# Block kernel: four more feed-forward column tiles by plain products, and one modulation sum moved

### What is the reference?

```python
def swiglu(h, w_in, w_out):
    g, u = jnp.split(h @ w_in, 2, axis=-1)
    return (jax.nn.silu(g) * u) @ w_out
...
        ml = (jax.nn.silu(c) @ w_mod[i] + b_mod[i])[:, None, :]
...
        sh1, sc1, gt1, sh2, sc2, gt2 = jnp.split(ml, 6, axis=-1)
...
        xl = xl + gt1 * rms_norm(yl, g_mix_post[i])
        fl = swiglu(rms_norm(xl, g_ffn_pre[i]) * (1.0 + sc2) + sh2, w_ffn_in[i], w_ffn_out[i])
        xl = xl + gt2 * rms_norm(fl, g_ffn_post[i])
```

### What does the change do?

`QUICK` goes from 4 to 8: in the first half tiles 4 to 7 are done in plain form instead of quick form, and 14 tiles stay quick. Modulation part 11 leaves the query and key projections: its weight rows are loaded and summed at the first plain tiles of the feed-forward, its sum and its turn on TensorE follow tiles 5 and 6, and its sum lies in a buffer of the norms instead of one of its own. GpSimd no longer waits for it at the start of layer 1's attention. Around the norms before the feed-forward, VectorE, ScalarE and GpSimd do the same steps in another order, and 10 of 15 `keep_busy` matmuls go. Splits of the four transposed sums of activations are spread over more tiles. In the quick tiles VectorE's `quick_low` for the next tile comes ahead of two sums. The output product's token tiles take the PSUM banks in another order in both halves. Where "..." stands, buffers of part 11 are given their new places.

```diff
@@ -51,7 +51,7 @@
 PARTS = HALF // P
-QUICK = 4
+QUICK = 8
 QN = [(0, j) for j in range(QUICK, FH)] + [(1, j) for j in range(FH)]
@@ -197,13 +197,12 @@
     steps |= {("fo0L", KT + i): [64 + 2 * i, 65 + 2 * i] for i in range(12)}
-    steps |= {("qk1", 5 + i): [88 + i] for i in range(KT)}
+    steps |= {(("fi1L", 0), j): [86 + 2 * j, 87 + 2 * j] for j in range(1, 5)}
     loads = {("fi0", j - 1): steps["fi0", j] for j in range(2, 11 + KT) if ("fi0", j) in steps}
     loads |= {("fo0L", i): [57 + i] for i in range(1, KT - 1)}
     loads["fo0L", 0] = [56, 57]
     loads |= {("fo0L", KT - 1 + i): [64 + 2 * i, 65 + 2 * i] for i in range(12)}
-    loads["qk1", 4] = [88, 89, 90]
-    loads |= {("qk1", 5 + i): [91 + i] for i in range(5)}
+    loads |= {(("fi1L", 0), j): steps[("fi1L", 0), j + 1] for j in range(4)}
     steps["v0"] = list(range(2 * KT, 3 * KT))
...
@@ -635,6 +632,8 @@
                     eng.wait_ge(s_used, NT + HID_JOB)
+                if m == 91:
+                    eng.wait_ge(pre_lo, LOW["ffn1L"] + LT)
             elif mod_free(m):
@@ -660,7 +659,7 @@
                 return full_flat[:, TOK:]
-            return gate_b[:, b % 2, 0:256] if b < 3 else mod_row0[:, b % 2, :] if b < 11 else mod_row[:, 0, :]
+            return gate_b[:, b % 2, 0:256] if b < 3 else (mod_row0 if b < 11 else mod_row)[:, b % 2, :]
 
@@ -707,7 +706,7 @@
             elif pair:
-                eng.wait_ge(pre_tr, PRE["ffn1L"] + LT)
+                eng.wait_ge(mod_summed, 8)
             else:
@@ -970,9 +969,9 @@
             if name == ("fo1L", 0):
-                return (2, 6, 4, 0)[i]
+                return (4, 6, 2, 0)[i]
             return {"out0L": (4, 6, 0, 2), "out0C": (4, 6), "v1L": (4, 6, 0, 2), "v1C": (4, 6), "fo0L": (0, 4, 2, 6),
-                    "fo0C": (0, 4)}.get(name, (4, 0, 6, 2) if name[0] == "fo1L" else (0, 2, 4, 6))[i]
+                    "fo0C": (0, 4)}.get(name, (4, 6, 0, 2) if name[0] == "fo1L" else (0, 2, 4, 6))[i]
 
@@ -1199,7 +1198,6 @@
                     pool.wait_ge(rel_in, 16 * 32)
-                    pool.wait_ge(mod_turned, 12)
                 for x in range(2):
@@ -1218,9 +1216,9 @@
             pre("ffn1L", 1)
+            feed(sp(("fi1L", 0)))
             post("out1L", 3)
             pre("ffn1L", 2)
-            feed(sp(("fi1L", 0)))
             pre("ffn1L", 3)
@@ -1761,10 +1759,6 @@
                     act.activation(c_k[:, i - KT, SEQ:], ps(bank + 1, 0, CTX), ACT.Copy).then_inc(fe1_act, 1)
-                for m in late_loads.get(("qk1", i), ()):
-                    mod_load(act, m)
-                if i == 12:
-                    mod_copy(11)
             def layer1_values(name, tiles, n):
@@ -1809,17 +1803,18 @@
             square_sum(1)
-            pre_high("ffn1L", 0, L_TILES)
+            pre_high("ffn1L", 0, L_TILES, whole=False)
+            feed(sp(("fi1L", 0)))
             post_square("out1L", 3, KT)
             square_sum(2)
-            feed(sp(("fi1L", 0)))
+            pre_round("ffn1L", 0, L_TILES)
             pre_high("ffn1L", 1, L_TILES)
             square_sum(3)
             feed(sp(("fi1L", 0)) + 1)
             pre_high("ffn1L", 2, L_TILES)
             pre_high("ffn1L", 3, L_TILES)
-            ffn_in(("fi1L", 0), QUICK, SEQ, {0: lambda: (quick_t_high(1, 0), quick_t_high(2, 1)),
-                                             1: lambda: (quick_t_high(3, 2), quick_t_high(4, 3))},
+            ffn_in(("fi1L", 0), QUICK, SEQ, {1: lambda: quick_t_high(1, 0), 2: lambda: quick_t_high(2, 1),
+                                             5: lambda: (quick_t_high(3, 2), mod_copy(11)), 6: lambda: quick_t_high(4, 3)},
                    {QUICK - 1: lambda: quick_high(0, 0)})
@@ -1925,7 +1920,7 @@
                 free |= {b: (s_used, NT + HID_JOB) for b in range(7, 11)}
-                free |= {11: (mod_turned, 11)}
+                free |= {11: (pre_tr, PRE["ffn1L"] + LT)}
                 for m in late_steps.get(at, ()):
@@ -2028,16 +2023,16 @@
                             quick_sum(dve, n + 1, "s3")
-                        if j in hooks:
-                            hooks[j]()
                         dve.wait_ge(w_used, ring_no[s + 2 * j] + 1)
                         dve.wait_ge(fp_copied, Q_COPIED + 2 * n + 2)
                         dve.tensor_tensor(quad[:, 0:QW], quick_ps(quick_banks(n)[0]), q_two, ALU.add).then_inc(f_11, 1)
                         if j + 1 < FH:
+                            quick_low(n + 1, 0)
                             quick_sum(dve, n + 1, "s2")
                             quick_sum(dve, n + 1, "s4")
-                            quick_low(n + 1, 0)
                         feed(s + 2 * j + 2)
+                    if j in hooks:
+                        hooks[j]()
 
@@ -2604,9 +2599,6 @@
 
-            for i in range(5, 5 + KT):
-                add_rows(("qk1", i))
-            modulation(11)
             for i in range(KT // 2, KT):
@@ -2643,28 +2635,28 @@
             pre_scale("ffn1L", 1, L_TILES)
-            pre_low("ffn1L", 0, L_TILES)
             gated(3)
             pre_modulate("ffn1L", 1, L_TILES)
+            pre_low("ffn1L", 0, L_TILES)
+            joined(3)
             pre_scale("ffn1L", 2, L_TILES)
-            joined(3)
             pre_low("ffn1L", 1, L_TILES)
+            pre_scale("ffn1L", 3, L_TILES)
             pre_modulate("ffn1L", 2, L_TILES)
-            pre_scale("ffn1L", 3, L_TILES)
             feed(sp(("fi1L", 0)) + 1)
             pre_low("ffn1L", 2, L_TILES)
             pre_modulate("ffn1L", 3, L_TILES)
             pre_low("ffn1L", 3, L_TILES)
-            ffn_in(("fi1L", 0), QUICK, SEQ, {0: quick_t_sums, 1: lambda: (quick_t_low(1, 0), quick_t_low(2, 1)),
-                                             2: lambda: (quick_t_low(3, 2), quick_t_low(4, 3))},
-                   {QUICK - 1: lambda: quick_first(0)})
+            ffn_in(("fi1L", 0), QUICK, SEQ, {0: quick_t_sums, 1: lambda: quick_t_low(1, 0), 2: lambda: quick_t_low(2, 1),
+                                             5: lambda: quick_t_low(3, 2), 6: lambda: quick_t_low(4, 3)},
+                   {QUICK - 1: lambda: (modulation(11), quick_first(0))})
             quick_in(0, QUICK, {})
             for j in range(QUICK, FH):
                 hid_low(0, j)
             quick_first(FH - QUICK)
             take_half(("fo1L", 0), FH)
-            quick_in(1, 0, {FH - 1: lambda: [hid_low(1, j) for j in range(2)]})
-            for j in range(2, FH):
+            quick_in(1, 0, {FH - 1: lambda: [hid_low(1, j) for j in range(4)]})
+            for j in range(4, FH):
                 hid_low(1, j)
@@ -3446,10 +3438,6 @@
                     pre_turn("mix1", C_TILES)
-                if i == 11:
-                    modulation_sum(11)
-                if i == 13:
-                    modulation_columns(11)
             tm_product("v1L", KT, h_act, L_TILES, two_halves("v1L"), before=claim_tile("v1L"))
@@ -3482,11 +3470,10 @@
             claim(4, 5)
-            keep_busy(4, 10)
+            keep_busy(4, 5)
             norm_turn(2)
-            claim(0)
-            keep_busy(0, 5)
-            ffn_in(("fi1L", 0), QUICK, 0, SEQ, {QUICK - 1: lambda: gate_turn(3)}, "ffn1L", lambda: norm_turn(3))
+            ffn_in(("fi1L", 0), QUICK, 0, SEQ, {5: lambda: modulation_sum(11), 6: lambda: modulation_columns(11),
+                                                QUICK - 1: lambda: gate_turn(3)}, "ffn1L", lambda: norm_turn(3))
             quick_in(0, QUICK, {})
```

More of the change, by code:

```diff
@@ L409, in build @@
             silu_g = sb("silu_g", [P, 2, SEQ], scope=s1)
-            with ExitStack() as s2:
-                mod_sum1 = sb("mod_sum1", [P, D], scope=s2)
             s13_hi = sb("s13_hi", [P, UNIT], F32R, scope=s1)
@@ L589, in mod_slot @@
                 return m - 3 * KT + 2 if m < 3 * KT + 6 else MOD_RING + (m - 3 * KT - 6) % 4
-            return MOD_SPARE + m % (2 if m < MOD_LATE + 2 * KT else MOD_HOLD if m < 11 * KT else MOD_HOLD - 1)
+            return MOD_SPARE + m % (2 if m < MOD_LATE + 2 * KT else MOD_HOLD)
         def mod_place(m):
@@ L598, in mod_place @@
                     return mod_raw0[:, n - MOD_SPARE, :]
-                return mod_raw[:, n - MOD_SPARE, :]
+                return mod_raw[:, n - MOD_SPARE, :] if n < MOD_SPARE + MOD_HOLD - 1 else full_flat
             return mod_early[:, n, :] if n < MOD_RING else \
@@ L627, in sum_place @@
                 return mod_sum0[:, lane if b == 7 else b - 6, :]
-            return xs[:, lane, :] if b < 7 else mod_sum1[:]
+            return xs[:, lane, :]
         def mod_load(eng, m):
```

### What did one profiled run look like?

The page is one execution under the profiler, slowest core; times in us unless marked ns, Lnnn a source line. Parts: engine busy times, 40 slices in busy tenths (PEclk is TensorE's granted clock), DMA queues, the critical chain, the costliest instruction groups (busy, mean ns, idle before and its releaser), DMA issues.

```text
span 1626.7 us, 27464 instructions
## 1 busy us (share of the span) xinstructions
PE 1581.5 (97%) x10334; PEld 1384.1 (85%) x10334; DVE 1042.4 (64%) x1710; ACT 738.1 (45%) x1401; POOL 333.7 (21%) x277
## 2 busy tenths in 40 slices
PE   6999999999899999998999999999999999999998
PEld 4878887778899999997887788888888899889986
DVE  5955567718988878867787533017872788258843
ACT  4342226737544444433336442237873645235632
POOL 2311233034000000000002044233433410420042
PEclk9999999999999999999999999999999999999999
DMA  9843211023154344337893539324012233323332
GB/s 356 276 130 82 50 27 53 2 78 91 50 169 128 114 141 142 121 139 247 320 321 131 168 114 243 86 78 130 16 53 77 73 97 109 125 80 106 108 113 76
DMA packets 176371, 204.21 MB, mean 126 GB/s; under 512 B 16664, under 2 KB 138864, under 8 KB 175856
## 3 DMA queue, kind: packets, MB, share of 16 engines
q1 hardware_dynamic: 162232, 156.62, 31.0%
q10 hardware_dynamic: 14008, 45.83, 8.7%
HBM read 187.97 MB, written 12.88 MB: 123 GB/s over the span
## 4 chain that ended last, share of the span: by engine, by line
PE 86%; DVE 5%; ACT 3%; issue 2%; DMA 1%; POOL 1%; SPq 0%; DVEq 0%; ACTq 0%; POOLq 0%
PE ps L2789 26%; PE ps L3347 18%; PE ps L2742 13%; PE ps L2966 11%; PE ps L3159 3%; PE ps L3102 3%; PE ps L3065 3%; PE ps L3022 2%; PE ps L2898 1%; PE ps L3043 1%; PE ps L2859 1%; PE ps L2771 1%; DMA mod_early<-in_w_mod 1%; DVE prob L2060 1%; ACT junk L1251 1%
## 5 line engine op out<-in xcount | busy, mean ns | idle before, releaser
L676 POOL TENSOR_TENSOR w_lo<-w_raw,w_hi 128x1024 fp32r<-128x1024 f32 (+2 forms) x88 | 219.9, 2501 | 642.2 <-ACT w_hi L1264 642.0
L1264 ACT ACTIVATE w_hi<-w_raw 128x1024 fp32r<-128x1024 f32 (+2 forms) x202 | 204.3, 1013 | 212.5 <-PE ps L2789 152.5
L676 DVE TENSOR_TENSOR w_lo<-w_raw,w_hi 128x1024 fp32r<-128x1024 f32 (+1 forms) x111 | 126.7, 1144 | 91.5 <-ACT w_hi L1264 91.3
L2742 PE MATMUL ps<-h_hi,w_hi 128*128 128x512 f32 (+1 forms) x480 | 142.8, 354 | 1.3 <-DVE h_lo L1866 1.1
L3347 PE MATMUL ps<-hc_hi,h_hi 128*128 128x384 f32 x420 | 141.0, 336 | 2.9 <-ACT x_u L1311 2.3
L3347 PE MATMUL ps<-hc_hi,h_lo 128*128 128x384 f32 x420 | 140.3, 334 | 0.0
L3347 PE MATMUL ps<-hc_lo,h_hi 128*128 128x384 f32 x420 | 140.3, 334 | 0.0
L2742 PE MATMUL ps<-h_hi,w_lo 128*128 128x512 f32 (+1 forms) x480 | 140.3, 349 | 0.0
L2742 PE MATMUL ps<-h_lo,w_hi 128*128 128x512 f32 (+1 forms) x480 | 139.5, 348 | 0.0
L2789 PE MATMUL ps<-w_hi,h_hi 128*128 128x512 f32 x408 | 128.1, 395 | 5.3 <-DVE w_lo L676 4.1
L2789 PE MATMUL ps<-w_lo,h_hi 128*128 128x512 f32 x408 | 126.7, 392 | 0.0
(11 more groups left out here) (404 smaller groups left out, 3864.4 us busy)
## 6 DMA issues: line engine op xcount, KB each, us to landing
w_raw<-in_w_ffn_in SPq DMA_DIRECT2D x88, 512.0 KB, 3.9
w_raw<-in_w_ffn_out SPq DMA_DIRECT2D x66, 512.0 KB, 3.9
mod_raw<-in_w_mod ACTq DMA_DIRECT2D x40, 512.0 KB, 6.1
mod_early<-in_w_mod SPq DMA_DIRECT2D x30, 512.0 KB, 10.1
w_raw<-in_na_w_in SPq DMA_DIRECT2D x29, 512.0 KB, 3.7
gate_b<-in_w_mod ACTq DMA_DIRECT2D x18, 512.0 KB, 4.6
hid_far<-full SPq DMA_DIRECT2D x22, 384.0 KB, 2.3
xs<-hid_far SPq DMA_DIRECT2D x22, 256.0 KB, 6.1
```

Of the source, the lines that this page charges most:

```text
L676: eng.tensor_tensor(w_lo[:, ring(u), cols], w_raw[:, u % RAW, cols], w_hi[:, ring(u), cols].bitcast(F32), ALU.subtract).then_inc(low_ready ...
L1264: act.activation(w_hi[:, ring(u), cols], w_raw[:, u % RAW, cols], ACT.Copy).then_inc(w_hi_done, 1)
L2742: mm = pe.matmul(o[0], sta(x, o), mov(y, o), start=first and n == 0, stop=last and n == 2)
```

### What were the times without the change?

| | |
|---|---|
| time, median of 3 | 1628.51 us (1627.66 to 1629.49) |
| the profiled execution's own time | 1628.51 us |
| its span | 1626.7 us |
| granted TensorE clock, mean | 0.995 |
| TensorE matmul busy | 1581.5 us, 97% of the span |
| VectorE / ScalarE / GpSimd busy | 1042.4 / 738.1 / 333.7 us (64 / 45 / 21%) |
| TensorE's share of the chain that ended last | 86% |

### Faster or slower?

The kernel now needs 0.59% more time.

The changed kernel takes 1638.68 us (median of four, 1635.91 to 1642.09); the kernel before 1628.73 us beside it. The ratio is 1.0059, 95% interval 1.0045 to 1.0074: slower by about 0.6%, some 10 us. The profiled execution took 1637.66 us, with a span of 1635.9 us, 9.2 us above the one of before.

The account below looks back on a forecast made before the run. TensorE was taken to set the pace, through matmul time per tile and few holes at the seams. Terms +3.3 (plain tiles) - 3.2 (waits given back) + 1.5 (bank wait) = +1.6 us gave 1630.1 us, 8 in 10 between 1626.3 and 1633.6.

Parts of the forecast that it names:

- the norms: Before the feed-forward: faster scaling of the third token tile and ten fewer filler matmuls start the feed-forward about 1.7 us sooner.
- a wait of 1.07 us: Before the feed-forward: TensorE's wait for the low part of the last token tiles goes with the new order, saving 1.07 us.
- TensorE was not waiting for VectorE where tiles turn plain: First half's four tiles turned plain: VectorE gets much lighter, but TensorE was not waiting for it; no gain counted.
- The bank order: First half's output product begins in banks 4 and 5, still held by the last quick tile: new wait of about 1.5 us.
- Plain against quick tiles: Feed-forward, first half: four tiles turning from quick to plain add 4 x 0.83 = 3.3 us of matmuls on TensorE.
- the 0.79 us wait ahead of the first quick tile: Wait for the first sum of quick weights goes, as the splits that delayed it are spread out: 0.79 us saved.
- Part 11: Same work moved from the query and key projections, where TensorE did not wait for it: worth nothing.
- The forecast's other way out: Earlier norms help every seam, lighter plain tiles remove holes, no bank-change wait: about 1625.0 us; faster by over 0.2% given 0.15.

### Why was the prediction wrong?

The prediction was 1630.1 us (1626.3 to 1633.6), most likely within 0.2% of before; the kernel took 1638.68 us, 0.6% slower. Two steps failed. It had no term for the place where the second half's quick tiles end, which cost 5.0 us; and it let the norms give back 1.7 us and a wait of 1.07 us, which gave back nothing.

**The main cause, which it missed.** In the second half of the feed-forward, the change moves a batch of `hid_lo` subtractions on VectorE from inside the last quick tile to right behind it, and makes it four instead of two. They then stand in front of the addition that frees PSUM banks 6 and 7 of that tile. They took 6.89 us, and TensorE waited 3.03 us for the two banks, with its granted clock down to 0.59 in the four microseconds that followed. The stretch from there to the last columns went from 51.80 to 56.77 us. With only the subtractions put back as they were, it took 51.97 us, and the whole kernel was 1.0021 times the one before instead of 1.0059. The prediction said only that TensorE was not waiting for VectorE where tiles turn plain. It never asked what VectorE does between the last quick tile and the addition that frees its banks: for the second half it put this at nothing, without a reason.

**Why four subtractions took 6.89 us.** This is read from the traces; no run took GpSimd's work away. Two of the four took 0.68 us each, as the subtraction does elsewhere. The other two took 2.90 and 2.87 us, and each ended 0.55 us after a weight split of GpSimd's (2.62 and 2.53 us long). The Trainium skill (SBUF — State Buffer, section "Who interferes with whom") says that a VectorE instruction with two SBUF inputs contends with a GpSimd instruction that reads SBUF, that the ports they share are an exclusive lock for which the order of issue decides who blocks, and that a VectorE instruction with at most one SBUF input, outside its two-port modes, does not contend. The trace agrees: the subtractions have two SBUF inputs and were stretched, and the addition, which reads PSUM and one SBUF operand, took 0.69 us in the kernel before while GpSimd was splitting too. A smaller sum with two SBUF inputs right behind that addition took 1.42 us there, against 0.41 us in the changed kernel, where GpSimd was quiet. By an estimate from two such subtractions in 1.29 us, four without GpSimd would have ended at about 1562.8 us, before ScalarE's copy for the addition was ready at 1563.49 us. So the late place and GpSimd's splits seem to be needed together. The first two of the four already took 5.69 us, so the place weighs more than the number by that trace, but no run parts them.

**The bank order.** That the output product would begin in banks that the last quick tile still holds, for about 1.5 us, was right for the first half: the wait was 1.40 us, and the stretch became 1.5 us shorter with the old order. For the second half the prediction gave no term. There the new order asks for bank 6 after one token tile, 1.4 us of work, where the old one had two tiles with free banks ahead of it. With the old bank orders alone put back, the wait in the second half was 1.64 us instead of 3.03 us, the clock stayed at 1.00, the stretch took 53.86 us, and the kernel was 1.0021 times the one before. So of the second half's 5.0 us the old order on VectorE takes away 4.8 us and the old bank order 2.9 us.

**Plain against quick tiles.** 3.3 us were forecast for the four tiles. With only these four tiles turned plain in the kernel before, it took 1631.32 us against 1629.18 us, ratio 1.0012 (1.0002 to 1.0022); its stretch from the second token half's first product to the first half's output product was 2.4 us longer, which is 3.2 us for the tiles less the 0.79 us wait ahead of the first quick tile. That wait went away as forecast, but not for the reason given, that the splits behind it are spread out: it went with the splits left as they were. The first quick tile comes four tiles later, and its sum's low part was ready 2.0 us ahead of it.

**The norms.** The feed-forward was to start 1.7 us sooner, as the scaling of the third token tile would no longer be slowed by GpSimd and ten filler matmuls (results that nobody reads) would go. The scaling did take 0.75 us instead of 2.62 us. But VectorE now does one more step ahead of it and waits 0.90 us for ScalarE on the way, so the third tile's transposes came 11.90 us after the first ones of the stage (11.58 us before), no sooner. The feed-forward still started 1.5 us sooner after those first transposes (13.0 us against 14.5 us), because the five fillers that stood between the third tile's transposes and the feed-forward's first product were gone. That was lost again: the second token half started after 22.49 us, against 22.52 us before. With the other five fillers gone too, TensorE idled 3.07 us, its granted clock fell to 0.69, and the 24 products in front of the last token tile's transposes took 4.48 us instead of 3.06 us; so those transposes, and VectorE's last `h_lo` behind them, came no earlier. With those five fillers put back, the clock stayed at 1.00, the products took 2.99 us and the stage 21.92 us, 0.6 us less; then VectorE set its end. The wait of 1.07 us for the last tile's low part was to go as well. It is the time from the last tile's transposes to its `h_lo`, less the rest of the first token half's products, and it moves with the transposes, so it stayed at 1.08 us.

**Part 11.** Worth nothing, as forecast. Its matmuls cost 1.1 us in the feed-forward and had cost about as much in the projections: from the columns of an earlier part (922.03 us before, 922.10 us changed) to the norms' first transposes it was 333.28 us before (332.97 us with only the four tiles turned plain) and is 332.10 us in the changed kernel, and 332.08 to 332.10 us in the five other profiled kernels without part 11 there. TensorE waited for it at neither place.

**The sum.** From the start of the second token half to the last columns, the changed kernel lost 10.3 us: 5.0 us after the second half's quick tiles, 1.5 us at the first half's bank change, 2.4 us in the plain tiles, 1.1 us for part 11, and 0.4 us in between, of which 0.3 us went away with the subtractions put back. It had started that stretch 1.1 us earlier, the time of part 11 in the projections. The forecast's other way out, about 1625.0 us with no wait at the bank change, lies 3.6 us below what its own terms give without that wait (1628.6 us), and no run shows such gains. The timed medians of the kernels with parts put back lie 0.6 to 1.9 us lower than these terms give. They ran on another occasion than the changed kernel, and executions of one kernel differ by up to 6.4 us; at the columns of that earlier part, ahead of all that was changed, the profiled ones stand between 920.41 and 923.53 us. So the terms rest on the traces, and the remainder stays open.

### What carries over to other kernels?

At the seam between two stages, ask which instruction frees the first buffers that the next stage claims, and keep work for later out of its way on that engine, above all work that reads the same memory as a busy neighbour. Let the next stage begin in buffers that have long been free. Here the first care alone took the stretch from 56.77 to 51.97 us, and the second alone to 53.86 us. Before filler matmuls are taken away, look at where they stand and what the matmuls behind them are for. Fillers in front of work that is ready cost their own time. Fillers in a hole that stays anyway can keep the clock up for the matmuls behind it, and if a chain runs through those matmuls, they are not idle time.

### What did the runs show of the hardware?

TensorE idle for 3.03 and 3.07 us came out of it with a lower granted clock (0.59 and 0.69 over four microseconds, between its levels of 1.2 and 2.4 GHz). After a wait of 1.64 us in the kernel with the old bank orders, and after one of 1.79 us in the kernel with fillers put back at the norms, it stayed at 1.00. In the second half's hole the slow clock by itself cost 1.57 us: with six fillers in it the wait ended at the same point, but the stretch took 55.20 us instead of 56.77 us, in one execution of each. The Trainium skill (TensorE: Matmul & The Clock Gate, section "Why this matters for your kernels") warns of idle gaps between bursts of matmuls in mid-kernel. The traces agree, with 0.59 and 0.69 behind the two longest gaps of these stages.

On VectorE, a subtraction of 128x512 with two SBUF inputs took 0.68 us alone and up to 2.90 us while GpSimd split a weight unit; an addition with one input in PSUM and one in SBUF kept its 0.69 us beside such a split.
